# Six adaLN projection units of layer 1 moved into the dense feed-forward loop of layer 0

**Profiler page.** One profiled execution on the slowest core, in us unless ns is written; L12 is line 12 of the kernel. 1 busy time (PEld: TensorE's weight loads), 2 busy tenths in 40 slices (PEclk: granted clock), 3 DMA queues, 4 the chain that ended last, 5 costly groups with the idle time before them and its releaser, 6 DMA issues.

```text
span 1545.7 us, 21857 instructions
## 1 busy us (share of the span) xinstructions
PE 1489.1 (96%) x7705; PEld 1215.9 (79%) x7705; DVE 1162.4 (75%) x1004; ACT 968.0 (63%) x945; POOL 125.5 (8%) x180
## 2 busy tenths in 40 slices
PE   5999999999998999999999999999999999999996
PEld 3866799996876788888878878878888887887884
DVE  2577544445668378888888888888888888888886
ACT  3554543445454457777777777777777777777773
POOL 2521410000020201000000000000000000000001
PEclk8999999999999989999999999999999999999998
DMA  9976885558661779999999999999999999999991
GB/s 331 338 267 227 293 264 196 183 179 290 250 210 59 279 282 365 397 366 393 366 350 394 373 356 376 376 363 365 383 370 362 384 370 354 385 370 341 394 390 64
DMA packets 222630, 489.13 MB, mean 316 GB/s; under 512 B 9041, under 2 KB 42145, under 8 KB 222577
## 3 DMA queue, kind: packets, MB, share of 16 engines
q1 hardware_dynamic: 215024, 466.38, 83.3%
q0 software_dynamic: 7552, 22.03, 4.7%
HBM read 479.53 MB, written 8.85 MB: 316 GB/s over the span
## 4 chain that ended last, share of the span: by engine, by line
PE 91%; DVE 4%; ACT 2%; issue 1%; DMA 1%; POOL 0%; POOLq 0%; SPq 0%; DVEq 0%; ACTq 0%
PE ps L1783 24%; PE ps L1788 24%; PE ps L1784 24%; PE ps L1798 4%; PE ps L1805 3%; PE ps L1799 3%; PE ps L1829 2%; PE ps L2225 2%; DMA raw<-in_w_ada 1%; PE ps L2004 1%; PE ps L1961 1%; PE ps L1840 1%; DVE sm L1366 1%; PE ps L1885 1%; PE ps L1852 1%
## 5 line engine op out<-in xcount | busy, mean ns | idle before, releaser
L1230 DVE TENSOR_TENSOR w_lo<-raw,w_hi 128x2048 fp32r<-128x2048 f32 (+1 forms) x397 | 905.4, 2285 | 192.5 <-ACT w_hi L840 190.8
L840 ACT ACTIVATE w_hi<-raw 128x2048 fp32r<-128x2048 f32 (+1 forms) x397 | 757.8, 1913 | 255.9 <-PE ps L1784 236.3
L1783 PE MATMUL ps<-w_hi,x_hi 128*128 128x512 f32 (+1 forms) x1216 | 434.8, 369 | 1.4 <-DVE region L1453 1.4
L1784 PE MATMUL ps<-w_hi,x_lo 128*128 128x512 f32 (+1 forms) x1216 | 427.0, 363 | 0.0
L1788 PE MATMUL ps<-w_lo,x_hi 128*128 128x512 f32 (+1 forms) x1216 | 284.6, 364 | 0.0
L1783 PEld LDWEIGHTS ps<-w_hi,x_hi 128*128 128x128 f32 x1216 | 228.8, 188 | 40.6 <-DVE region L1453 1.6
L1784 PEld LDWEIGHTS ps<-w_hi,x_lo 128*128 128x128 f32 x1216 | 228.8, 188 | 36.5
L1788 PEld LDWEIGHTS ps<-w_lo,x_hi 128*128 128x128 f32 x1216 | 206.8, 188 | 39.6
L1783 PE MATMUL ps<-w_hi,h_hi 128*128 128x512 f32 x520 | 204.7, 394 | 4.9 <-DVE h_lo L1567 4.3
L1784 PE MATMUL ps<-w_hi,h_lo 128*128 128x512 f32 x520 | 204.1, 393 | 0.0
L1788 PE MATMUL ps<-w_lo,h_hi 128*128 128x512 f32 x520 | 139.1, 392 | 0.0
(11 more groups left out here) (270 smaller groups left out, 1085.9 us busy)
## 6 DMA issues: line engine op xcount, KB each, us to landing
raw<-in_moe_w_gate SPq DMA_DIRECT2D x112, 1024.0 KB, 6.7
raw<-in_moe_w_up SPq DMA_DIRECT2D x112, 1024.0 KB, 6.9
raw<-in_moe_w_down SPq DMA_DIRECT2D x112, 1024.0 KB, 7.0
raw<-in_w_ada SPq DMA_DIRECT2D x48, 1024.0 KB, 7.1
raw<-in_w_in SPq DMA_DIRECT2D x20, 960.0 KB, 7.7
raw<-in_ffn_w_gate SPq DMA_DIRECT2D x11, 1024.0 KB, 5.4
raw<-in_ffn_w_up SPq DMA_DIRECT2D x11, 1024.0 KB, 6.3
raw<-in_ffn_w_down SPq DMA_DIRECT2D x11, 1024.0 KB, 5.1
```

The source lines that it names most:

```text
L840: act.activation(split_hi(c, slice(0, width(c))), raw[:, r % NRAW, 0:width(c)], ACT.Copy).then_inc(hi_done, 1)
L1230: dve.tensor_sub(split_lo(c, n), raw[:, raw_of(c) % NRAW, n], split_hi(c, n)).then_inc(lo_done, 1)
L1783: pe.matmul(out, xh, split_hi(c, w), start=start, stop=False, skip_group_check=True)
L1784: last = pe.matmul(out, xl, split_hi(c, w), start=False, stop=False, skip_group_check=True)
```

**Timings so far.**

- median of three runs: 1547.64 us (1546.86 to 1548.24)
- profiled execution: 1547.64 us, span 1545.7 us
- TensorE matmul busy: 1489.1 us (96%)
- VectorE busy: 1162.4 us (75%)
- ScalarE busy: 968.0 us (63%)
- HBM: 488 MB, mean 316 GB/s
- share of the chain that ended last: PE 91%, DVE 4%, ACT 2%

**Task.**

```python
def _modulation(silu_cond, w_ada_l, b_ada_l):
    m = (silu_cond @ w_ada_l + b_ada_l)[:, None, :]
    return jnp.split(m, 6, axis=-1)

def _swiglu(t, wg, wu, wd):
    return (jax.nn.silu(t @ wg) * (t @ wu)) @ wd
...
# each layer, for each stream
h = rmsnorm(x, pre) * (1 + scale) + shift
x = x + gate * rmsnorm(mixer(h), post)
# the same again with the channel mixer: dense on layer 0, experts on layer 1
```

**Patch.** Section (1,1) is units (1,4) to (1,7), and section (1,0) is units (1,0) to (1,3). Units (1,4) to (1,7) were done by TensorE ahead of the dense layer, units (1,0) and (1,1) after block 8 of the dense loop, and units (1,2) and (1,3) between the layers. Now they are done in blocks 6 (4, 5), 7 (6, 7), 8 (0, 1) and 9 (2, 3) of the dense loop. The fetch order, the row copies, the column transposes and the section arithmetic move with them, and the PSUM banks of the two sections change.

```diff
--- before.py
+++ after.py
@@ -126,13 +126,13 @@
         if l == 0:
             units += ada(0, 4, 5, 0, 1) + win[0:1] + ada(0, 6, 7) + win[2:3] + ada(0, 2, 3) + win[4:5] + win[1:6:2] + win[6:] + ada(0, 8, 9, 10, 11)
         else:
-            units += win[:2] + ada(1, 2, 3, 8, 9, 10, 11) + win[2:]
+            units += win[:2] + ada(1, 8, 9, 10, 11) + win[2:]
         if l:
             units += ada(1, 12, 13, 14, 15) + wo[:2] + ada(1, 16) + wo[2:3] + ada(1, 17) + wo[3:] + ada(1, 18, 19, 20, 21, 22, 23)
         else:
             units += wo[:1] + ada(0, 12, 13, 14, 15, 16, 17, 18) + wo[1:2] + ada(0, 19, 20, 21) + wo[2:]
-            units += ffn[:2] + ada(0, 22, 23) + ada(1, 4, 5, 6, 7) + ffn[2:29]
-            units += ada(1, 0, 1) + ffn[29:]
+            units += ffn[:2] + ada(0, 22, 23) + ffn[2:23] + ada(1, 4, 5) + ffn[23:26] + ada(1, 6, 7) + ffn[26:29]
+            units += ada(1, 0, 1) + ffn[29:31] + ada(1, 2, 3) + ffn[31:]
     return units
 
 
@@ -146,8 +146,8 @@
 
 
 SECTIONS = [(l, k) for l in range(DEPTH) for k in (1, 0, 2, 3, 4, 5)]
-ROW_BANK = {(0, 1): 0, (0, 0): 0, (1, 1): 2, (1, 0): 1}
-COL_BANK = {(1, 0): 6, (0, 1): 1, (0, 0): 1, (0, 4): 6, (1, 4): 6, (1, 5): 7}
+ROW_BANK = {(0, 1): 0, (0, 0): 0, (1, 1): 1, (1, 0): 1}
+COL_BANK = {(0, 1): 1, (0, 0): 1, (0, 4): 6, (1, 4): 6, (1, 5): 7}
 
 
 ITEM_ADA = [{0: 12, 1: 13, 2: 14, 3: 15, 4: 16, 5: 17, 8: 18, 9: 19}, {8: 16, 9: 17}]
@@ -987,9 +987,12 @@
                 silu(FFN_U + 2)
                 for f in range(NFF - 1):
                     block(0, FFN_U + 2 + 3 * f, f, begun=f == 0)
+                    if f == 7:
+                        rows(1, 1)
                 split[0] = FFN_U + 2 + 3 * (NFF - 1)
                 split_to(FFN_U + 3 * NFF)
                 split_to(win_u(1, 0) + 1)
+                rows(1, 0)
                 h_round(NFF - 1)
                 split_to(win_u(1, 0) + 2)
 
@@ -1117,7 +1120,6 @@
                     for s in range(2):
                         post_sq(0, 1, s)
                     norm_sq(1, 0, 0)
-                    rows(1, 0)
                     norm_scale(1, 0, 0)
                     norm_sq(1, 0, 1)
                     norm_h(1, 0, 0)
@@ -1197,7 +1199,6 @@
                 norm_h(l, 1, 1)
                 if l == 0:
                     norm_hi(l, 1, 1)
-                    rows(1, 1)
                     split_to(FFN_U + 3)
                     ffn()
             route()
@@ -1469,11 +1470,12 @@
 
                 hidden(0)
                 for f in range(NFF - 1):
-                    block(0, FFN_U + 2 + 3 * f, f, begun=f == 0, middle={0: (0, 5), 3: (1, 1)}.get(f))
+                    block(0, FFN_U + 2 + 3 * f, f, begun=f == 0, middle={0: (0, 5), 8: (1, 1)}.get(f))
                 split[0] = FFN_U + 2 + 3 * (NFF - 1)
                 split_to(FFN_U + 3 * NFF)
                 split_to(win_u(1, 0) + 1)
                 h_rest(NFF - 1)
+                section(1, 0)
                 split_to(win_u(1, 0) + 2)
 
             def route():
@@ -1660,7 +1662,6 @@
                     gated(0, 1, 1)
                     dve.wait_ge(nrs, 5)
                     residual(0, 1, 1)
-                    section(1, 0)
                     for s in range(2):
                         norm_h(1, 0, s)
                         norm_lo(1, 0, s)
@@ -1822,8 +1823,8 @@
                     same = [i for i in range(m) if row_bank(i) == row_bank(m)]
                     if same:
                         pe.wait_ge(row_evac, same[-1] + 1)
-                    if row_bank(m) == 1:
-                        pe.wait_ge(mod_ready, m)
+                        if row_bank(m) == 1:
+                            pe.wait_ge(mod_ready, same[-1] + 1)
                 pe.wait_ge(raw_in[r % NRAW], 16 * (r // NRAW + 1))
                 for kt in range(4):
                     last = pe.matmul(row_ps(m)[CG * kt:CG * kt + CG, :], cond[:, 4 * h + kt, i, :],
@@ -2078,8 +2079,9 @@
                 ada(l, 22 - 2 * l)
                 norm_T(l, 1, 0)
                 ada(l, 23 - 2 * l)
-                for n in (22, 23) if l else (4, 5, 6, 7):
-                    ada(1, n)
+                if l:
+                    ada(1, 22)
+                    ada(1, 23)
 
             def dense():
                 def gate_up(t, c, up):
@@ -2110,16 +2112,17 @@
                         columns(0, 5)
                     if f == 1:
                         gate_cols(0, 1, 1)
-                    if f == 3:
+                    if f == 5:
                         pe.wait_ge(g_evac, 2)
+                    if f == 8:
                         columns(1, 1)
                     gate_up(0, c + 1, 1)
-                    if f == 0:
-                        pe.wait_ge(row_evac, SECTIONS.index((1, 1)) + 1)
+                    if f == 9:
+                        ada(1, 2)
+                        ada(1, 3)
                     down(0, c + 2, f, first=f == 0)
-                    if f == 8:
-                        ada(1, 0)
-                        ada(1, 1)
+                    for n in {6: (4, 5), 7: (6, 7), 8: (0, 1)}.get(f, ()):
+                        ada(1, n)
 
                 for s in range(2):
                     if s:
@@ -2134,6 +2137,7 @@
                     block(FFN_U + 2 + 3 * f, f)
                 f, c = NFF - 1, FFN_U + 3 * NFF - 1
                 hidden_T(f)
+                columns(1, 0)
                 pe.wait_ge(f_hi, f + 1)
                 pe.wait_ge(f_lo, f + 1)
                 for s in range(2):
@@ -2349,13 +2353,9 @@
                         norm_T(0, 0, s)
                     columns(0, 1)
                 else:
-                    for n in (2, 3, 8):
+                    for n in (8, 9, 10, 11):
                         ada(1, n)
-                    columns(1, 0)
-                    ada(1, 9)
                     norm_T(1, 0, 0)
-                    ada(1, 10)
-                    ada(1, 11)
                 def w_in_unit(j, h, s):
                     if j >= 3 and h == 0:
                         pe.wait_ge(win_evac[s], NWIN * l + j - 2)
```

**Estimate beforehand.** TensorE was taken to bound the dense layer: 5.55 us for six units less 0.6 us given back, +5.0 us on 1547.6, sums to 1552.6 us. The forecast was 1552.3 us, between 1549.6 and 1554.2 in 8 cases of 10.

**Effect.** Slower: a run takes 0.86% more time than it did.

The changed kernel takes 1560.22 us (median of four runs, 1557.31 to 1561.16), the kernel before 1547.25 us beside it. The ratio is 1.0086, with a 95% interval of 1.0074 to 1.0097: 13 us slower. It is taken over fast executions alone; two of the changed kernel's 29, at 1676.33 and 1677.06 us with a granted clock of 0.84, are slow ones and left out.

What follows compares the result with a forecast made beforehand.

Steps and rivals of the forecast that it cites:

- Six units cost 0.925 us each in the dense loop, 5.55 us: Dense loop: a pair of ada units takes 1.85 us on the chain, so six moved units add 5.55 us.
- The chain in the dense loop holds nothing but TensorE's matmuls, so only TensorE's work counts: Dense layer: TensorE bounds it, its chain of waits holds only matmuls, and the next block's follow without a gap.
- Units taken out ahead of the dense layer give back about 0.6 us: Ahead of the dense layer: without four units TensorE waits for x_lo's first half; about 0.6 us back, the rest idle.
- The stretch between the layers gets no shorter, because ScalarE's chain sets it: Border to layer 1: ScalarE squares the second stream until 383.35 and starts modulation at 383.47 either way; counted 0.
- Taking TensorE's filling out between the layers counts 0: Border to layer 1: two units, mrow copy and column transposes leave; token transposes could end 0.6 us earlier, counted 0.
- Column transposes of section (1,0) cost nothing in the wait for the last hidden block: End of the dense layer: these transposes move into the wait for the last hidden block, at no cost.
- The strongest way to end not slower: Border to layer 1 gives back two units and column transposes, 2.9 us: 1549.7 us; within 0.2% had chance 0.23.

**Why the prediction was wrong.**

The way was right, the size was not: 1552.3 us was forecast, in a range of 1549.6 to 1554.2 us, and 1560.22 us was measured. The forecast counted the matmuls of the six units and 0.6 us given back. It put ScalarE's order in the dense loop, and TensorE's clock behind idle time, at nothing. (Its point also lies 0.3 us under its own sum of 1552.6 us, with no reason stated.)

**The main cause of the measured 13 us** is in four parts, by the profiled executions of before and after, whose spans differ by 13.4 us. Six units of TensorE work moved out of stretches where they cost nearly nothing into a loop without spare time on TensorE: 5.55 us. ScalarE's copy of the row sums of four of these units was put ahead of the weight splits of the next block and waited there 6.78 us, which cost TensorE 2.67 us of standing still and 1.6 us at the lower clock, 4.3 us by these rows; with the copy moved behind the splits the dense layer was 3.91 us shorter. The stretch between the layers lost its filling, and after 3.22 us of idle time the projection of layer 1 ran at the lower clock at first: 3.05 us. The attention ran partly at the lower clock, 1.90 us, and why it did stays open. Against that, the stretch up to the dense layer was 0.81 us shorter (part of it spread between executions), the stretch between the layers 0.24 us, and small places in the dense layer gave about 0.3 us, 0.19 us of it in the wait for the last hidden block. With the copy moved behind the splits and the idle stretch filled with extra matmuls the same kernel took 1552.86 us. That lies inside the forecast's range, but in part by luck: the attention took 62.69 us there, 1.06 us more than before, for which the forecast had no term.

Point by point:

- **Six units cost 0.925 us each in the dense loop, 5.55 us: right.** With the copy moved behind the splits alone, the dense layer took 202.01 us against 196.37 us before, 5.64 us more.
- **The chain in the dense loop holds nothing but TensorE's matmuls, so only TensorE's work counts: this step failed.** It was true of the rows of before, and it was carried over to an order of ScalarE's work that was new. ScalarE takes its instructions in order; the copy waits for a unit at the end of block 7 and stood ahead of the splits that block 8 needs. The copy itself takes 0.60 us; its place cost 2.67 + 1.6 = 4.3 us by the rows, and moving it took 3.91 us off the dense layer. The diff showed both places. The Trainium skill's page "PSUM — Partial Sum Buffer", section "Engine vs sequencer instructions", says that ScalarE's queue is strictly first in, first out. The trace agrees: the splits started at 336.08 us behind the copy, and at 328.20 us with the copy moved behind them.
- **Units taken out ahead of the dense layer give back about 0.6 us: about right.** From the start of unit (0,23), which the four stood behind, to the first product of the dense layer took 4.43 us before and 3.99 us after, 0.44 us less. The 2.93 us of idle time left there were counted at nothing, and rightly: the six microseconds behind them ran at 1.00.
- **The stretch between the layers gets no shorter, because ScalarE's chain sets it: nearly right.** With two units and the column transposes gone it went from 8.82 us to 8.58 us.
- **Taking TensorE's filling out between the layers counts 0: this step failed.** The prediction priced the idle time by when the next matmul could start, and not by the rate at which it would run. After 3.22 us of idle time the first six microseconds of the projection ran at a granted clock of 0.50, 17 matmuls where 32 had run, and the projection took 3.05 us more. Twelve extra matmuls in that idle time took the kernel from 1560.22 to 1556.78 us, and two units put back there took it to 1554.38 us, of which 1.85 us is their price in the dense loop; in both the projection was back at 53.7 us. The Trainium skill's page "TensorE: Matmul & The Clock Gate", section "HAM oscillation — how this bites in real kernels", describes this for waits on DMA: waits between bursts of matmuls throttle TensorE again, so that the next burst starts at the lower clock. The trace agrees, with 0.50 behind the wait and 1.00 where it was filled; not every wait here was followed by the lower clock, as the 2.93 us ahead of the dense layer show.
- **Column transposes of section (1,0) cost nothing in the wait for the last hidden block: right.** From the last transposes of the hidden block to the first product behind them took 2.24 us before and 2.05 us after.
- **The strongest way to end not slower, the stretch between the layers giving back 2.9 us: it did not happen.** The stretch gave back 0.24 us, and the projection behind it took 3.05 us more.

What stays open is the attention's part. TensorE's waits there are nearly the same in both traces (8.6 and 7.9 us in all, none longer than 1.6 us), and the granted clock differs over the stage, before and after:

```profile
440.02:501.65 61.63, 52.45 (x410) 39.16 (x410) 51.14 (x132) 33.16 (x120) 4.92 (x8) 1.00 0.36 126
```

```profile
451.57:515.10 63.53, 55.47 (x411) 41.04 (x410) 51.30 (x132) 32.68 (x119) 5.42 (x9) 0.95 0.37 127
```

With the copy moved the stage was at 1.00 and 61.65 us, with the extra matmuls at 0.92 and 62.55 us, with both at 0.92 and 62.69 us, with two units back at 0.97 and 62.05 us. No edit touched the attention. The clock can also differ between executions of one kernel: with the copy moved, two runs had a mean granted clock of 0.988 over the whole kernel and two, about 3 us longer, had 0.984. What decides it, such as the moment at which the attention starts, was not tried.

**What to carry to other kernels.**

When work moves on one engine, look at where its consumers stand in the order of the other engines: a short copy placed ahead of work that the next stage needs holds that work up for as long as the copy waits. Work that fills a wait of TensorE was nearly free there (four units taken out of one gave back 0.44 us) and cost its full time, 0.925 us a unit, in a loop where TensorE did not wait; taking it out of the wait can also cost the clock of the matmuls that come next. So price an idle stretch by its length and by the rate of what follows it.

**What the runs showed of the hardware.**

Adding 12 matmuls (3.00 us) in the idle time between the layers made the kernel 3.4 us faster. Idle time of TensorE was not followed by the lower clock every time: in the changed kernel a wait of 2.93 us ahead of the dense layer was followed by six microseconds at 1.00, a wait of 2.67 us at block 8 by a window of four microseconds at 0.64, and one of 3.22 us between the layers by six at 0.50. With the copy moved, the same 3.2 us between the layers were followed by a granted clock of 0.76 over six microseconds, and the projection took 55.02 us, not 56.75 us.
